# Modulation blocks of a two-layer hybrid trunk: from the first group's retention into its projections and scan, with x loaded ahead of the first blocks

## The chip, the cores and the metric

One Trainium2 chip, all 8 cores, one program. Each core takes six segments of 256 tokens: cores 0 to 3 take one latent sequence (four segments, with its cached states) and two context requests, cores 4 to 7 six context requests each. Nothing passes between cores. The metric is the device time of the slowest core in microseconds (us).

## The reference

Two layers, each of them `trunk_layer`; `silu(c) @ w_ada[l] + b_ada[l]` gives six vectors of 1,024 per layer, which shift, scale and gate the two halves of a layer:

```python
def trunk_layer(x, mod, states, p, pos):
    sh1, sc1, g1, sh2, sc2, g2 = jnp.split(mod[:, None, :].astype(x.dtype), 6, axis=-1)
    h = rmsnorm(x, p['norm1_g']) * (1.0 + sc1) + sh1
    mix, new_states = mixer(h, states, p, pos)
    x = x + g1 * mix
    h = rmsnorm(x, p['norm2_g']) * (1.0 + sc2) + sh2
    x = x + g2 * conv_ffn(h, p)
    return x, new_states
```

`mixer` projects h once and runs three head groups on it: bidirectional retention (q, k, v, g; 384 columns each), a bidirectional SSD scan (z, xbc with a width-4 convolution, dt), and a bidirectional RG-LRU (256 channels, with gates and a convolution). Their outputs go through `w_out`. `conv_ffn` is a gated MLP of width 2,816 with a width-3 convolution. A last RMSNorm ends the trunk. Outputs are the two token arrays and the final states of the three scans. sh1 and sc1 are needed for the first norm of a layer; g1, sh2, sc2 and g2 only once the mixer's output is there.

## The kernel before

The program is written by hand for five engines, with semaphores between them (`tick`, `at`, `q.wait_ge`). A core works on two groups of segments: group 0 has four segments (1,024 tokens), group 1 two (512 tokens). The order is layer 0 group 0, layer 0 group 1, layer 1 group 0, layer 1 group 1. Each (layer, group) runs retention (`*_ret`), the merged projections with LRU and convolutions (`*_mid`), the SSD scan (`*_ssdscan`), the output projection, the second norm, and the MLP.

**Weights.** All weights pass through slots of SBUF (`wbuf`, 8 KB per partition each). A weight block ("piece") is at most 1,024 rows by 512 columns: 2 MB of f32 in HBM, 1 MB of bf16 in SBUF. The modulation matrix has twelve such blocks per layer, `("ada", 0)` to `("ada", 11)`; blocks 0 to 3 hold sh1 and sc1, 4 to 7 g1 and sh2, 8 to 11 sc2 and g2. `order` is the order of loading and `used` the order of use. A loop gives each piece the slot whose last user comes first; until the output projection of group 0 only slots 0 to 2 may be used (3 to 5 lie under other buffers; the first three pieces use them once). All loads are issued by GpSimd's own program, in `order`: `load_free(upto)` issues those whose slot's last user has rank at most `upto`, and waits on that user before each. So a call holds GpSimd until TensorE has been through these users.

**Modulation.** `pe_ada` multiplies one block with the two conditioning vectors: 32 matmuls of two columns into a few columns of a PSUM bank. `dve_mod` adds the bias. Blocks 0 to 3 of layer 0 come first of all, behind the norm's sums; those of layer 1 stand in the scan of layer 0 group 0 (one after each of the chunks 1 to 4). Blocks 4 to 11 stand in the retention of group 0: 4 after q, 5 after k, 6 and 7 after the products Ktok x Vs, and 8 to 11 in rounds 2, 5, 8, 11 of the twelve rounds of scores (L733), all in bank 7. `dve_mod(l, 4, 12, 7)` ends the retention on VectorE, and TensorE waits for it before z, which needs bank 7.

**Retention, group 0.** TensorE projects q, k, v by chunks of 128 tokens into five banks (L666); VectorE rotates q and k (L1468 to L1477, rope tables) and takes the head means out of v (L1484 to L1488); GpSimd scales v for the states (Vs, L1861). Then TensorE makes the segment states (L689), VectorE chains them (L1505 to L1520), and TensorE projects g (L702). Twelve rounds follow: scores (L717), mask on VectorE (Am, L1537), products (L745, L751), and per two rounds a variance (L724) with roots on ScalarE and the norm on VectorE (L1528, L1530).

**Projections and scan.** TensorE does lru (L769), z (L778), gates, dt, then 14 blocks x of xbc (L833), with VectorE's convolutions (L1587) and the LRU recurrences between. After `dve_ylru`, SP loads the SSD's initial states into `Z.S0` (L580), whose place was taken by LRU buffers. VectorE multiplies them by flags (L1681) and runs the chain of chunk states (L1694, L1697) with GpSimd's Vss (L1887) and TensorE's L885; then eight rounds of the scan.

**The start.** SP issues in its program's order: cT, pk, x for tokens 0 to 511 (8 DMAs), ctab, x for 512 to 1,023 (8), flags, s0lru, pkf, cmat, the rope tables (2), the retention's initial states, and x of group 1. GpSimd issues the first four blocks once pk has landed, and the next ones once x has (`ld_x01`).

## Time and profile before

| | us |
|---|---|
| median of 3 runs | 1857.47 (1857.47 to 1875.55) |
| profiled execution | 1861.87 |
| its span, slowest core (core 1) | 1860.3 |
| spans of the 8 cores | 1835.8 to 1860.3 |

The page holds the busy time of each engine (TensorE 77% of the span, VectorE 67%, ScalarE 49%, GpSimd 20%), and the chain that ended last. PE is TensorE, PEld its weight loads, DVE VectorE, ACT ScalarE, POOL GpSimd, SP the engine that only issues DMAs here. Times of rows are us from the start of core 1's span, and L123 is a line of the kernel before.

### The profile page before, as it was taken

Reading aid. Unit: us, or ns where it says so; the run is one execution under the profiler, and the core shown is the slowest. Engines: PE = TensorE matmul, PEld = TensorE weight load, DVE = VectorE, ACT = ScalarE, POOL = GpSimd, SP = SyncE. Lnnn points to the kernel's source line nnn. Section 1 sums busy time; section 2 is a strip of 40 time slices with the busy share of each in tenths; the row PEclk is TensorE's granted clock in tenths of the full one; section 3 lists DMA queues with packets and bytes.
Section 4 is the critical chain, followed back from the end, with each engine's and each line's share of the span. In section 5 each row is a group of like instructions: output and inputs, shape, how many; then the busy total and the mean of one; then the engine's idle time right before and its main releaser. Section 6 shows DMA issues by size and latency. Waiting matters only on the chain.

```text
span 1860.3 us, 29933 instructions; the slowest of 8 cores (1835.8 to 1860.3 us)
## 1 busy us (share of the span) xinstructions
PE 1431.0 (77%) x10338; PEld 945.2 (51%) x10338; DVE 1237.7 (67%) x1902; ACT 904.4 (49%) x1518; POOL 377.6 (20%) x410
## 2 busy tenths in 40 slices
PE   0666844776998988689895784467699898867987
PEld 0334532435886544348653453243588754533863
DVE  1676477837998346749865747874799934674874
ACT  1533663436555446345643367433655554633562
POOL 1442005710000200510034200571000020061000
PEclk9978976988999989799997897688899999978999
DMA  9967311363423331289736630105442334127965
GB/s 184 171 105 125 70 23 43 58 101 70 92 55 68 64 69 20 50 138 175 126 68 102 122 72 7 43 1 90 81 92 36 61 71 75 34 50 112 163 116 164
DMA packets 49956, 156.52 MB, mean 84 GB/s; under 512 B 13840, under 2 KB 21904, under 8 KB 40592
## 3 DMA queue, kind: packets, MB, share of 16 engines
q0 software_dynamic: 27072, 130.65, 41.0%
q1 hardware_dynamic: 22736, 23.96, 4.1%
q8 instruction: 86, 1.41, 0.3%
q14 instruction: 62, 0.51, 0.1%
HBM read 271.83 MB, written 13.39 MB: 153 GB/s over the span
## 4 chain that ended last, share of the span: by engine, by line
PE 35%; DVE 25%; issue 17%; DMA 8%; ACT 7%; POOL 5%; SPq 1%; DVEq 1%; POOLq 0%; ACTq 0%
PE psd L629 10%; DVE uacc L1835 10%; DMA wbuf<-wpk 6%; DVE actT L1825 5%; PE psd L998 4%; PE psd L893 4%; PE psd L666 2%; PE psd L833 2%; POOL X L1897 2%; PE psd L702 2%; PE psd L1023 2%; PE psd L769 2%; DMA xT<-xT 2%; DVE cacc L1587 2%; PE psd L778 1%
## 5 line engine op out<-in xcount | busy, mean ns | idle before, releaser
L1023 PE MATMUL psd<-h2T,wbuf 128*128 128x258 bf16 x4224 | 480.2, 275 | 33.6 <-DVE h2T L1556 28.9
L1023 PEld LDWEIGHTS psd<-h2T,wbuf 128*128 128x128 bf16 x4224 | 409.4, 98 | 105.0 <-issue 43.3
L504 POOL DMA_DIRECT2D wbuf<-wpk x168 | 90.0, 538 | 1156.7 <-PE psd L1023 495.5
L629 PE MATMUL psd<-actT,wbuf 128*128 128x512 bf16 x1056 | 243.1, 389 | 24.0 <-DVE uacc L1837 20.7
L1396 ACT ACTIVATE uacc<-psd,pk 128x512 f32<-128x512 f32 x264 | 195.8, 770 | 45.3 <-PE psd L1023 44.5
L1837 DVE SCALAR_TENSOR_TENSOR uacc<-psd,pk,uacc 128x512 f32<-128x512 f32 x264 | 198.2, 751 | 28.5 <-DVE uacc L1835 1.4
L1835 DVE SCALAR_TENSOR_TENSOR uacc<-psd,pk,uacc 128x512 f32<-128x512 f32 x264 | 196.6, 745 | 26.4 <-ACT uacc L1396 26.4
L1778 DVE SCALAR_TENSOR_TENSOR xT<-psd,modT,xT 128x512 f32<-128x512 f32 x96 | 71.8, 748 | 198.5 <-PE psd L629 115.4
L629 PEld LDWEIGHTS psd<-actT,wbuf 128*128 128x128 bf16 x1056 | 105.1, 100 | 152.8 <-issue 38.5
L1384 ACT ACTIVATE uacc<-uacc 128x512 f32<-128x512 f32 x132 | 83.4, 632 | 191.7 <-DVE uacc L1837 191.6
L893 PE MATMUL psd<-X,cmat 128*128 128x384 f32 x192 | 95.2, 656 | 39.9 <-POOL X L1897 39.9
L666 PE MATMUL psd<-wbuf,hT 128*128 128x384 bf16 x576 | 106.8, 336 | 18.2 <-ACT hT L1100 10.7
L1587 DVE SCALAR_TENSOR_TENSOR cacc<-psd,pk,cacc 128x512 f32<-128x512 f32 x126 | 92.7, 748 | 15.6 <-ACT cacc L1222 6.5
L998 PE MATMUL psd<-ycT,wbuf 128*128 128x512 bf16 x384 | 97.9, 408 | 5.7 <-ACT ycT L1332 5.7
L833 PE MATMUL psd<-hT,wbuf 128*128 128x259 bf16 x672 | 96.3, 307 | 2.8 <-ACT gi L1211 2.7
L1825 DVE TENSOR_TENSOR actT<-uacc,uacc 128x512 bf16<-128x512 f32 x132 | 90.1, 683 | 1.2 <-ACT uacc L1384 1.2
L893 PEld LDWEIGHTS psd<-X,cmat 128*128 128x128 f32 x192 | 47.2, 258 | 74.8 <-issue 65.5
L1897 POOL TENSOR_TENSOR X<-cmat,laT 128x768 f32<-128x768 f32 x48 | 77.2, 1627 | 37.7 <-PE psd L893 37.6
L666 PEld LDWEIGHTS psd<-wbuf,hT 128*128 128x128 bf16 x576 | 55.5, 101 | 52.7 <-issue 23.6
L833 PEld LDWEIGHTS psd<-hT,wbuf 128*128 128x128 bf16 x672 | 71.5, 109 | 19.6 <-issue 3.4
L1887 POOL TENSOR_TENSOR Vss<-XStok,dte 128x384 bf16<-128x384 bf16 x48 | 43.1, 922 | 134.4 <-DVE dte L1641 127.3
L998 PEld LDWEIGHTS psd<-ycT,wbuf 128*128 128x128 bf16 x384 | 39.5, 104 | 57.9 <-issue 18.7
(218 smaller groups left out, 2111.4 us busy)
## 6 DMA issues: line engine op xcount, KB each, us to landing
wbuf<-wpk POOLq DMA_DIRECT2D x72, 1024.0 KB, 14.7
wbuf<-wpk POOLq DMA_DIRECT2D x32, 704.0 KB, 8.0
wbuf<-wpk POOLq DMA_DIRECT2D x24, 768.0 KB, 8.2
wbuf<-wpk POOLq DMA_DIRECT2D x32, 256.0 KB, 6.1
xT<-xT SPq DMA_DIRECT2D x24, 256.0 KB, 22.2
yT<-yo SPq DMA_DIRECT2D x24, 256.0 KB, 2.1
o_ssd<-Sst SPq DMA_DIRECT2D x24, 192.0 KB, 2.0
wbuf<-wpk POOLq DMA_DIRECT2D x8, 512.0 KB, 7.7
```

The lines of the kernel that those rows point to most:

```text
L629: ins = e.matmul(out=ps[bank][:, :], lhsT=wv[:, kc, :], rhs=bufs[g].actT[:, kc, tb * 512:(tb + 1) * 512], start=(kc == 0), stop=(kc == 21))
L666: ins = e.matmul(out=ps[i % 5][:, 0:384], lhsT=chunk(hT, kc, c), rhs=wv[:, kc, :], start=(kc == 0), stop=(kc == 7))
L833: ins = e.matmul(out=pair(pd[x % 3])[:, s2, 0:259], lhsT=wv[:, kc, (fc % 4) * 128:(fc % 4 + 1) * 128], rhs=hT[:, kc, 2 * p + s2, 0:259], s ...
L893: ins = e.matmul(out=ps[2 * own + half][:, 0:384], lhsT=STRICT[d], rhs=Z.X[:, d, 3 * half:3 * half + 3, :].rearrange("p a b -> p (a b)"), ...
L998: ins = e.matmul(out=ps[1 + i % 5][:, :], lhsT=wv[:, kc, :], rhs=B.ycT[:, kc, tb * 512:(tb + 1) * 512], start=(kc == 0), stop=(kc == 7))
L1023: ins = e.matmul(out=pair(pd[u % 4])[:, s2, 0:258], lhsT=wv[:, kc, j * 128:(j + 1) * 128], rhs=B.h2T[:, kc, 2 * p + s2, :], start=(kc == 0 ...
L1396: e.activation(out=ua[:], in_=pair(pd[u % 4])[:, :, 1:257], func=AF.Identity, scale=pk[:, l, wc:wc + 1], bias=pk[:, l, wb:wb + 1]).then_in ...
L1587: ins = e.scalar_tensor_tensor(out=ca[:], in0=x3[:, :, tap:tap + 256], scalar=pk[:, l, wc + tap:wc + tap + 1], in1=ca[:], op0=ALU.mult, op ...
L1825: e.tensor_tensor(out=B.actT[:, i // ntb, (i % ntb) * 512:(i % ntb + 1) * 512].rearrange("p (a b) -> p a b", a=2), in0=B.uacc[(2 * i + 1) ...
L1835: e.scalar_tensor_tensor(out=ua[:], in0=u3[:, :, 0:256], scalar=pk[:, l, wc:wc + 1], in1=ua[:], op0=ALU.mult, op1=ALU.add).then_inc(*tick( ...
L1837: e.scalar_tensor_tensor(out=ua[:], in0=u3[:, :, 2:258], scalar=pk[:, l, wc + 2:wc + 3], in1=ua[:], op0=ALU.mult, op1=ALU.add).then_inc(*t ...
L1897: ins = e.tensor_tensor(out=Z.X[:, d, :, :], in0=bc(TRI[d].unsqueeze(1), [128, 6, 128]), in1=bc(Z.la[:, d, c, :].unsqueeze(2), [128, 6, 12 ...
```

## The change

Blocks 4 to 11 leave the retention of group 0. Block 4, 5 and 6 are multiplied in the xbc loop behind blocks x = 7, 10 and 12 (bank 6, after the decays' exponentials have been read from it), block 7 at the head of the SSD scan, and blocks 8 to 11 one per chunk of the scan (bank 1); in layer 0 the four blocks of layer 1 follow in chunks 4 to 7. The order of loading follows: q, k, v, g, lru, z and both xbc pieces come ahead of ada 4. VectorE adds blocks 4 to 7 before the first product of the scan and blocks 8 to 11 after it. GpSimd's `load_free` ahead of the scan now reaches up to the use of ada 7. At the start, GpSimd issues ada 0 when ctab has landed (queued behind x's first half), ada 1 to 3 when all of x of group 0 has, and q and k when ada 0 has.

```diff
-        ADA = dict(q=(4,), k=(5,), v=(6, 7), s=(8, 9, 10, 11))
+        ADA_MID = {7: 4, 10: 5, 12: 6}
+        ADA_SCAN = {l: ([(l, p) for p in range(8, 12)] + ([(1, p) for p in range(4)] if l == 0 else [])) for l in range(L)}
...
-            ret0 = [p for n in ("q", "k", "v", "g") for p in mine(l, 0, (n,)) + ada(l, ADA.get(n, ()))] + ada(l, ADA["s"])
-            rest = mine(l, 0, ("xbc", 0), ("xbc", 1)) + (ada(1, range(4)) if l == 0 else []) + mine(l, 0, *outs, *ups, ("dn", 0), ("dn", 1))
-            order += ret0 + mine(l, 0, ("lru",), ("z",)) + rest
-            used += ret0 + mine(l, 0, ("z",), ("lru",)) + rest
+            ret0 = mine(l, 0, ("q",), ("k",), ("v",), ("g",))
+            rest = ada(l, range(7, 12)) + (ada(1, range(4)) if l == 0 else []) + mine(l, 0, *outs, *ups, ("dn", 0), ("dn", 1))
+            order += ret0 + mine(l, 0, ("lru",), ("z",), ("xbc", 0), ("xbc", 1)) + ada(l, range(4, 7)) + rest
+            used += ret0 + mine(l, 0, ("z",), ("lru",), ("xbc", 0)) + ada(l, range(4, 7)) + mine(l, 0, ("xbc", 1)) + rest
...
-                if (l, g, nm) == (0, 0, "q"):
-                    q.wait_ge(*at("dve_ada", 0, 0))
-                for piece in ADA[nm] if g == 0 and nm != "v" else ():
-                    pe_ada(q, e, l, piece, 7)
...
-            for piece in ADA["v"] if g == 0 else ():
-                pe_ada(q, e, l, piece, 7)
...
-                if g == 0 and w % 3 == 2:
-                    pe_ada(q, e, l, ADA["s"][w // 3], 7)
...
-            q.wait_ge(*(at("dve_ada", l, 4) if g == 0 else at("dve_ryt", *K, 3 * ntb - 1)))
+            if K == (0, 0):
+                q.wait_ge(*at("dve_ada", 0, 0))
+            elif g == 1:
+                q.wait_ge(*at("dve_ryt", *K, 3 * ntb - 1))
...
+                if g == 0 and x in ADA_MID:
+                    q.wait_ge(*at("act_sm", *K))
+                    pe_ada(q, e, l, ADA_MID[x], 6)
...
-            if g == 1:
+            if g == 0:
+                pe_ada(q, e, l, 7, 6)
+            else:
                 q.wait_ge(*at("dve_res2", l, 0, 10))
                 pe_unit(q, e, l, 0, 11, 7)
...
-                elif g == 1:
-                    q.wait_ge(*at("dve_res2", l, 0, 11))
+                else:
+                    q.wait_ge(*(at("dve_ada", l, 4) if g == 0 else at("dve_res2", l, 0, 11)))
...
-                if K == (0, 0) and 1 <= c < 5:
-                    pe_ada(q, e, 1, c - 1, 1)
+                if g == 0 and c < len(ADA_SCAN[l]):
+                    pe_ada(q, e, *ADA_SCAN[l][c], 1)
...
-                if (l, g) == (0, 0):
-                    q.wait_ge(*at("dve_ada", 1, 0))
+                if g == 0:
+                    q.wait_ge(*at("dve_ada", l, 8))
...
-            if g == 0:
-                dve_mod(q, e, l, 4, 12, 7)
...
+            if g == 0:
+                dve_mod(q, e, l, 4, 8, 6)
             attend(0)
...
+                if g == 0:
+                    dve_mod(q, e, l, 8, 12, 1)
...
-                if K == (0, 0) and 3 <= c < 6:
-                    load_free(q, e, rank[1, 0, ("ada", c - 3)])
+                if g == 0 and 2 <= c < len(ADA_SCAN[l]) + 1:
+                    al, piece = ADA_SCAN[l][c - 2]
+                    load_free(q, e, rank[al, 0, ("ada", piece)])
...
-            q.wait_ge(*at("ld_pk", 1))
-            load_next(q, e, 4)
+            q.wait_ge(*at("ld_tab", 0))
+            load_next(q, e, 1)
             q.wait_ge(*at("ld_x01", 7))
+            load_next(q, e, 3)
+            q.wait_ge(*at("w3", 0))
             load_free(q, e, -1)
...
-                load_free(q, e, rank[l, g, ("xbc", 0)])
+                load_free(q, e, rank[(l, 0, ("ada", 7)) if g == 0 else (l, 1, ("xbc", 0))])
```

## Rows read from the trace of the kernel before

**Rows 1.** page, the chain that ended last, share of the span
```profile
PE 35%; DVE 25%; issue 17%; DMA 8%; ACT 7%; POOL 5%; SPq 1%; DVEq 1%; POOLq 0%; ACTq 0%
```

**Rows 2.** windows: us, busy us per engine, TensorE clock, DMA share, GB/s
```profile
148.00:185.00 37.00, 22.02 (x254) 15.83 (x252) 23.88 (x27) 12.68 (x19) 9.06 (x8) 0.80 0.68 115
...
218.00:296.00 78.00, 38.42 (x284) 29.47 (x284) 60.04 (x90) 49.47 (x68) 5.71 (x8) 0.76 0.16 33
```

**Rows 3.** PE timeline, layer 0: start, us, instruction, [idle before <- releaser]
```profile
133.18 13.50 PE L702 MATMUL psd<-hT,wbuf 128*128 128x512 bf16 x48 [4.45 <-DMA wbuf<-wpk]
...
174.12 0.63 PE L751 MATMUL psd<-Qs,Sbf 128*128 128x256 bf16 x2
177.17 0.99 PE L946 MATMUL psd<-scT,wbuf 128*128 128x2 bf16 x32 [2.42 <-DMA wbuf<-wpk]
...
180.41 0.58 PE L724 MATMUL psd<-rsq,blk 128*128 128x512 bf16 x1 [0.95 <-ACT rsq L1177]
184.70 10.03 PE L769 MATMUL psd<-hT,wbuf 128*128 128x259 bf16 x64 [3.71 <-DMA wbuf<-wpk]
```

**Rows 4.** DVE timeline, layer 0, retention
```profile
102.32 0.56 DVE L1477 TENSOR_TENSOR Ktok<-rt,rt 128x384 bf16<-128x384 f32 x1
105.30 0.56 DVE L1484 TENSOR_REDUCE vm<-psd 128x6 f32<-128x384 f32 x1 [2.42 <-ACT Vtok L1154]
...
144.92 0.56 DVE L1520 TENSOR_TENSOR KVs<-KVs,Sin 128x384 f32<-128x384 f32 x1
148.22 2.36 DVE L1537 TENSOR_TENSOR Am<-psd,rmask 128x1024 bf16<-128x1024 f32 x2 [2.75 <-PE psd L717]
```

**Rows 5.** PE timeline, layer 1, first projection after the retention
```profile
1073.69 9.29 PE L769 MATMUL psd<-hT,wbuf 128*128 128x259 bf16 x64 [3.54 <-DMA wbuf<-wpk]
```

**Rows 6.** DVE timeline, layer 1, retention
```profile
984.86 0.56 DVE L1477 TENSOR_TENSOR Ktok<-rt,rt 128x384 bf16<-128x384 f32 x1
993.39 0.56 DVE L1484 TENSOR_REDUCE vm<-psd 128x6 f32<-128x384 f32 x1 [7.97 <-ACT Vtok L1154]
...
1035.15 0.56 DVE L1520 TENSOR_TENSOR KVs<-KVs,Sin 128x384 f32<-128x384 f32 x1
1037.25 2.36 DVE L1537 TENSOR_TENSOR Am<-psd,rmask 128x1024 bf16<-128x1024 f32 x2 [1.54 <-PE psd L717]
```

**Rows 7.** timeline of all engines, the start
```profile
50.88 4.27 ACT L1093 ACTIVATE sq<-xT 128x512 bf16<-128x512 f32 x8 [19.52 <-DMA xT<-xT]
...
63.20 0.18 DVE L1424 TENSOR_TENSOR modT<-psd,pk 128x32 f32<-128x32 f32 x1
...
75.94 0.56 DVE L1468 TENSOR_TENSOR rt<-psd,rope 128x384 f32<-128x384 f32 x1
```

**Rows 8.** L504: six loads; landing of that at 813.4, of two at 845
```profile
L504 POOL DMA_DIRECT2D wbuf<-wpk x6: 527/528/535, 813.4 to 845.0; - x6
...
DMA to landing us min/median/max: 22.3/22.3/22.3
...
DMA to landing us min/median/max: 17.6/20.3/22.9
```

**Rows 9.** L536: the two rope loads issued at 828
```profile
DMA to landing us min/median/max: 51.2/54.6/58.0
```

**Rows 10.** PE timeline, transposes behind block x = 10
```profile
277.75 0.38 PE L820 MATMUL psd<-identb,BCT 128*128 128x128 bf16 x4 [2.70 <-ACT Btok L1277]
```

**Rows 11.** L504: landing of a block issued alone at 262.5
```profile
DMA to landing us min/median/max: 7.6/7.6/7.6
```

**Rows 12.** L580: landing of the two SSD state loads at 290.6
```profile
DMA to landing us min/median/max: 2.4/2.4/2.5
```

**Rows 13.** L543: two 96 KB state stores issued at 133.5, beside blocks
```profile
DMA to landing us min/median/max: 13.6/14.5/15.5
```

**Rows 14.** DVE timeline, before the SSD chain
```profile
290.42 0.25 DVE L1641 TENSOR_TENSOR dte<-dtT,smT 128x96 f32<-128x96 f32 x1
...
295.51 0.95 DVE L1681 TENSOR_TENSOR Sst<-S0s,flags 128x768 f32<-128x768 f32 x1
```

## The prediction

> **What bounds the kernel now.** I read the page's chain of work first. No engine holds it: TensorE has 35%, VectorE 25%, waits for landing blocks 8% [rows 1]. So the question is which wait ends last in the stages touched, the first group's retention and what follows it, once per layer. The windows show the DMA engines 68% busy in the retention loop of layer 0 and 16% busy in its convolution loop [rows 2]: the change moves loads from the full stage to the empty one. Then the PE timeline: in layer 0 TensorE waits 4.45 us for block g, 2.42 us for ada 11 in the last round of the loop, and 3.71 us for lru [rows 3]. Layer 1 repeats them (3.54 us for lru [rows 5]) and has a longer one for v: VectorE stands idle for 7.97 us before its first mean [rows 6]. The VectorE rows say what would hold if the blocks were there: VectorE's own work ends at 102.88 (102.32 + 0.56) before v's means begin at 105.30, and its state chain ends at 145.48 before the first mask product at 148.22 [rows 4].
>
> **Part 1, retention without ada blocks (gain).** Four blocks now pass through three slots where twelve did. g is loaded when q is used and lru when k is used, both ahead of GpSimd's Vs loop; z follows that loop, xbc 0 follows g. Every step below is read from where the engine is held next, not from the wait's length.
> - v in layer 0: 105.30 - 102.88 = 2.4 us [rows 4].
> - g in layer 0: TensorE's wait is 4.45 us, but VectorE's chain is late next, so only 148.22 - 145.48 = 2.7 us [rows 3, 4].
> - ada 11 and lru in layer 0: the round before ada 11 ends at 174.75 (174.12 + 0.63), and the next product starts at 178.02 right behind ada 11's matmuls (177.17 + 0.99 us, pipelined): 3.3 us. Three earlier ada blocks stand in the loop (about 1 us of TensorE each); most of it is hidden by masks and roots, I take 0.2 each. The last variance, 180.41 + 0.58 = 181.0, moves to 177.1, and with lru landed the projections start there instead of at 184.70: 7.6 us in all [rows 3].
> - Layer 1: v 993.39 - 985.42 = 8.0; g 1037.25 - 1035.71 = 1.5; ada 11 and lru by the same steps as layer 0, 7.6 [rows 5, 6].
> Sum: 12.7 in layer 0 and 17.1 in layer 1.
>
> **Part 2, the start.** x and the tables have the DMA engines before the ada blocks. A stream of full blocks sustains one per 6.4 us: of six issues the first, at 813.4, lands after 22.3 us (835.7) and the last, at 845.0, after 22.9 us (867.9), so five more in 32.2 us [rows 8]. x's last block lands at 50.9 now [rows 7], having shared with four blocks: 50.9 - 4 x 6.4 = 25.3 us are left for x, the tables and their issue. With only ada 0 beside the second half of x it lands between 25.3 and 31.7; I take 29.5. Then ada 1 to 3 need about 2 + 3 x 6.4 us: ada 3 at 51 to 52, the modulation at 54 in place of 63.2 [rows 7]. That alone would be 9.2 us. But on SP's queue the rope tables now stand behind x in the middle of ada 1 to 3, q, k and v. The trace shows what that means: the same two rope transfers, issued at 828 under a stream of blocks, land after 51 and 58 us [rows 9], at the end of the stream. From 32, the stream is 3 x 6.4 + 3 x 0.75 x 6.4 = 33.6 us long, to 65.6; the rest of rope shares with the small lruw loads, so I put it at 70 (bounds 66.7, no starving, and 75.9, no gain). VectorE's first rotation is at 75.94 [rows 7]: gain 6, bounds 0 and 9.
> The Trainium skill, "DMA: Bandwidth & Descriptors", section "Queues, rings and completion order", says each DMA engine goes round the queues that have work, a whole packet (typically 9 to 17 descriptors) per turn. If that held for these rows, rope's 128 descriptors per engine would need some 8 to 14 turns, about ten to fifteen microseconds and not 58; the row speaks for one or two descriptors per turn.
>
> **Part 3, the projections (cost).** ada 4, 5, 6 stand after blocks 7, 10 and 12 of the xbc loop, about 0.9 us of TensorE each. VectorE's convolutions set this stage (60 of 78 us busy, TensorE 38) [rows 2], so one of them at most reaches it: 0.9 us. It lies under the next cost, as do the waits for `act_sm` and the addition for blocks 4 to 7.
>
> **Part 4, the scan's start (cost, and the term that decides).** Loads go out in order of freed slots: ada 7 when ada 5 is used, which stands behind the transposes of block 10 at 277.75 [rows 10], so at about 279.1; a lone block takes 7.6 us [rows 11], so it lands at 286.7. Before that ada 8 is issued (ada 6 used), and ada 9 (xbc 1 used) and ada 10 (ada 7 used) follow within 3 us. Three blocks are then queued: 286.7 + 3 x 6.4 = 305.9. In just this time SP fetches the SSD initial states, which it can't do earlier, since their place is taken by the LRU buffers until `dve_ylru`, about 290.5. Today no block is under way and they land in 2.4 us [rows 12], ahead of VectorE's need at 295.51 [rows 14]. Under the stream: rope's rate (2,048 rows in 58 us) gives 256 rows 7.3 us plus start, and the store of the LRU states is queued ahead of them: 301 at best; the ret states of 96 KB take 13.6 to 15.5 us under blocks [rows 13], so 304 to 306; at the latest they land with the stream's end, 306.6. I take 306, nearest to the two like-sized transfers. All of the state chain, the scan and GpSimd's products hang on it: 306 - 295.5 = 10.5 us, 21 in two layers; bounds 5 and 13 each.
> GpSimd is also held in this place until ada 7 is used. Its first Vss waits for `dve_dte` at 290.42 [rows 14]; with ada 7 used at about 288 the hold is just hidden, and would be hidden under the states anyway. In the scan the ada blocks (eight and four) stand in TensorE's idle, one per round, as four do already, and each slot is asked for again only after rounds of more than a block's 6.4 us: nothing, at most 1 us each for the four new ones in layer 1.
>
> **Sum.** 6 + 12.7 + 17.1 - 21 = 14.8 us gained. The profiled execution took 1861.9 us (span 1860.3), so 1847.1 by its own clock. It stands 4.4 above the median of the three runs, 1857.5; from the median the forecast is 1842.7.
>
> **The rivals.**
> - **The states come in time** (small transfers slip between blocks). For it: 2.4 us alone, and 384 KB is little. Against: rope and the ret states. It gives 35.8 - 1.8 = 34.0 gained, or 1823. Chance 0.22. By the Trainium skill, in the section named in part 2, it would be the case: 16 descriptors per engine are two turns.
> - **Slower: the blocks come slower than 6.4 us in the convolution loop**, as all cores load at once there. One chain of slots (ada 5, ada 7, ada 10) feeds it. It decides from where the states are 17.9 us late per layer (35.8 / 2), that is blocks of 8.9 us. At 10 us, ada 6 lands at 284.5, ada 7 at 294.5, the states at 324.5: 29 late, 58 - 35.8 = 22 lost, or 1880. For it: no row shows all cores streaming in just this place. Against: the stream of [rows 8]. Chance 0.07.
> - **The start gains nothing or loses**, since ada 1 to 3 now wait for x and rope for them: 6 to 8 less, or 1850. Chance 0.13.
> - **Forecast**: 0.58, own range 1834 to 1852.
>
> **Numbers.** 1843 us, range 1820 to 1857: it takes in the first and third rival. About 1% (18.6 us) is what a measurement can tell. Faster by over 1% (below 1839) comes from the first rival and the fast end of the forecast, 0.22 + 0.15; slower only from the second and stray mishaps, 0.07; the rest 0.56.
>
> **What would show it.** Right: no wait of TensorE for g, v or lru in the retention; the first mask product straight behind the state chain; projections at about 7.6 us after less loop. S0 landings of 13 to 17 us in place of 2.4, and VectorE idle before its first Sst, released by that DMA. Rope landing near 70 with modulation near 54. Wrong: S0 at 2 to 5 us; or TensorE waiting for ada blocks in the xbc loop; or modulation later than 63.

## The result, and the profile after

The changed kernel isn't faster. Its time is 1.0076 of the kernel before, with a 95% interval of 1.0051 to 1.0102 (20 executions of each, those in which a whole die was held at a lower clock left out). Timed twice more on later occasions, the same kernel stood at 1.0029 [1.0005, 1.0052] and 1.0023 [1.0006, 1.0039]: about 0.25%, or 5 us, slower is what came each time, and some 0.5% more came only at the first measurement. The prediction was 1843 us, 0.8% faster.

| | us |
|---|---|
| first measurement: changed / before, medians of all 20, none left out | 1877.8 / 1867.55 |
| later ones, medians of the executions that the ratio rests on | 1863.6 / 1860.4 and 1863.4 / 1859.6 |
| profiled execution of the changed kernel | 1871.73 (span 1870.2) |

First the view of the cores of the profiled execution, four of the eight.

```profile
core: us from the first to the last instruction, mean granted TensorE clock
core 0: 1844.3 us, clock 0.893
core 1: 1858.2 us, clock 0.885
...
core 4: 1870.1 us, clock 0.869
core 5: 1870.2 us, clock 0.865
```

Cores 4 and 5 are the slowest and have the lowest clock. The windows of one stretch, the MLP of layer 0 group 1, show where (us, busy us of TensorE, weight loads, VectorE, ScalarE, GpSimd, then granted clock, DMA share, GB/s); core 5 first, then core 1:

```profile
801.00:923.00 122.00, 118.09 (x799) 86.44 (x797) 89.12 (x130) 58.19 (x83) 9.80 (x19) 0.81 0.81 137
926.00:963.00 37.00, 37.00 (x142) 15.31 (x141) 19.98 (x43) 25.39 (x41) 2.65 (x5) 0.81 0.72 125
```

```profile
801.00:923.00 122.00, 114.51 (x850) 83.54 (x849) 94.84 (x149) 66.01 (x99) 12.69 (x25) 0.95 0.89 157
926.00:963.00 37.00, 37.00 (x183) 17.63 (x182) 19.55 (x36) 18.67 (x30) 6.84 (x5) 1.00 0.53 98
```

On core 5 the granted clock is 0.81, between its two usual levels of 0.5 (1.2 GHz) and 1 (2.4 GHz); core 1 has 0.95 and 1.00 there, full clock but for two stretches of 6.8 us at 0.5. From the MLP's start to the next q projection it takes 146.1 us, core 1 127.0 us. So core 1, which kept the clock, is the one to compare with the rows of before, which are core 1's too. The same line has a number one to seven lower or higher than in the rows of before.

The chain of work, answering to [rows 1], has less DMA (5% against 8%) and more TensorE. It is core 5's, so its share of TensorE holds the stretch at 0.81 too:

```profile
PE 40%; DVE 25%; issue 16%; ACT 7%; DMA 5%; POOL 5%; SPq 1%; DVEq 1%; ACTq 0%; POOLq 0%
```

The load of the DMA engines moved as intended: on core 1, against 0.68 and 0.16 in [rows 2], the retention loop and the convolution stage now show 0.22 and 0.43 (the last column but one):

```profile
136.00:171.00 35.00, 20.72 (x133) 13.69 (x132) 26.85 (x32) 11.90 (x18) 6.94 (x5) 0.85 0.22 43
201.00:283.00 82.00, 43.10 (x422) 34.01 (x418) 59.69 (x89) 50.03 (x69) 9.50 (x14) 0.71 0.43 72
```

The PE timeline of the retention of layer 0, then its DVE timeline, and PE in layer 1, for [rows 3 to 5]:

```profile
122.04 12.84 PE L697 MATMUL psd<-hT,wbuf 128*128 128x512 bf16 x48
...
169.91 0.38 PE L719 MATMUL psd<-rsq,blk 128*128 128x512 bf16 x1 [0.94 <-ACT rsq L1178]
170.14 5.53 PE L762 MATMUL psd<-hT,wbuf 128*128 128x259 bf16 x48
```

```profile
140.13 0.56 DVE L1521 TENSOR_TENSOR KVs<-KVs,Sin 128x384 f32<-128x384 f32 x1
140.61 2.35 DVE L1538 TENSOR_TENSOR Am<-psd,rmask 128x1024 bf16<-128x1024 f32 x2
```

```profile
1057.96 0.38 PE L719 MATMUL psd<-rsq,blk 128*128 128x512 bf16 x1 [0.94 <-ACT rsq L1178]
1058.28 3.96 PE L762 MATMUL psd<-hT,wbuf 128*128 128x259 bf16 x34
```

No row of the retention waits for a block any more: g (L697) has no bracket, the first mask (L1538) stands right behind the state chain, and the LRU projections (L762) right behind the last variance, at 170.14 in place of 184.70. In layer 1 they do so too, and v's means follow the rotations without a wait, which answers to [rows 6].

The start, for [rows 7]; core 1, all engines:

```profile
31.48 4.27 ACT L1094 ACTIVATE sq<-xT 128x512 bf16<-128x512 f32 x8 [9.86 <-DMA xT<-xT]
59.90 0.19 DVE L1425 TENSOR_TENSOR modT<-psd,pk 128x32 f32<-128x32 f32 x1 [16.04 <-PE psd L947]
...
72.64 0.56 DVE L1469 TENSOR_TENSOR rt<-psd,rope 128x384 f32<-128x384 f32 x1
```

And the scan's start, for [rows 12, 14]: the landing of the four loads of states (two per layer) and who waited for them; then VectorE, then TensorE.

```profile
L581 SPq DMA_DIRECT2D S0s<-s_ssd x4: 339/459/584, 275.3 to 1164.2; - x4
...
  DVE Sst L1680: 25.8, 2
...
DMA to landing us min/median/max: 13.2/16.2/18.5
```

```profile
275.46 4.83 DVE L1586 SCALAR_TENSOR_TENSOR cacc<-psd,pk,cacc 128x512 f32<-128x512 f32 x6
294.29 0.96 DVE L1680 TENSOR_TENSOR Sst<-S0s,flags 128x768 f32<-128x768 f32 x1 [13.99 <-DMA S0s<-s_ssd]
```

```profile
272.14 0.94 PE L947 MATMUL psd<-scT,wbuf 128*128 128x2 bf16 x32 [1.36 <-DMA wbuf<-wpk]
277.38 0.80 PE L886 MATMUL psd<-Vss,Btok 128*128 128x192 bf16 x4 [4.30 <-POOL Vss L1890]
...
310.91 1.62 PE L894 MATMUL psd<-X,cmat 128*128 128x384 f32 x2 [0.93 <-POOL X L1900]
```

VectorE is free at 280.3 (275.46 + 4.83) and stands until 294.29; over both layers it stands for 25.8 us. The states that took 2.4 us now take 13.2 to 18.5. TensorE also waits 1.36 us for ada 7 (L947), which costs nothing, since the first Vss comes later.

The first instruction of each stage on TensorE gives the whole account for core 1 (durations in us; the last column is the prediction's):

| stage | before | after | change | predicted |
|---|---|---|---|---|
| to the first q projection | 70.0 | 66.7 | -3.3 | -6 |
| L0 retention, lru, z | 148.0 | 134.5 | -13.5 | -12.7 |
| L0 xbc, convolutions | 74.7 | 76.2 | +1.5 | 0 |
| L0 chunk states to scan | 19.9 | 33.5 | +13.6 | +10.5 |
| L0 scan | 70.6 | 72.2 | +1.6 | 0 |
| to the q projection of layer 1 | 573.6 | 574.8 | +1.2 | 0 |
| L1 retention, lru, z | 149.4 | 131.4 | -18.0 | -17.1 |
| L1 xbc, convolutions | 74.5 | 76.7 | +2.2 | 0 |
| L1 chunk states to scan | 19.9 | 31.3 | +11.4 | +10.5 |
| L1 scan | 70.0 | 72.4 | +2.4 | 0 |
| the rest | 589.7 | 588.5 | -1.2 | 0 |
| sum | 1860.3 | 1858.2 | -2.1 | -14.8 |

34.8 us are gained (36.0 with the last row) and nearly all are given back. This is one execution of one core; the section on why the prediction was wrong has all cores.

### The profile page after: what moved, and what is told of

Read it like the earlier page. It is cut to its first block, busy times and chain, and to the rows that moved or that the text cites. A ratio compares the mean times of both kernels' runs of the same rounds, so it can differ in the third digit from the quotient of the medians.

```text
span 1870.2 us, 29942 instructions; the slowest of 8 cores (1844.3 to 1870.2 us)
## 1 busy us (share of the span) xinstructions
PE 1450.3 (78%) x10338; PEld 953.3 (51%) x10338; DVE 1240.7 (66%) x1904; ACT 902.5 (48%) x1518; POOL 376.0 (20%) x410
## 4 chain that ended last, share of the span: by engine, by line
PE 40%; DVE 25%; issue 16%; ACT 7%; DMA 5%; POOL 5%; SPq 1%; DVEq 1%; ACTq 0%; POOLq 0%
PE psd L630 11%; DVE uacc L1838 8%; PE psd L1024 6%; PE psd L999 5%; PE psd L894 4%; DVE actT L1828 4%; POOL X L1900 3%; PE psd L667 3%; PE psd L829 2%; DMA rope<-rope 2%; DMA S0s<-s_ssd 2%; PE psd L774 1%; DVE cacc L1586 1%; DVE uacc L1840 1%; DMA wbuf<-wpk 1%
## 5 line engine op out<-in xcount | busy, mean ns | idle before, releaser
L1024 PE MATMUL psd<-h2T,wbuf 128*128 128x258 bf16 x4224 | 491.8, 279 | 31.0 <-DVE h2T L1555 28.9
L1024 PEld LDWEIGHTS psd<-h2T,wbuf 128*128 128x128 bf16 x4224 | 415.9, 99 | 107.4 <-issue 40.5
L630 PE MATMUL psd<-actT,wbuf 128*128 128x512 bf16 x1056 | 250.5, 398 | 21.8 <-DVE uacc L1840 18.6
L1397 ACT ACTIVATE uacc<-psd,pk 128x512 f32<-128x512 f32 x264 | 195.3, 768 | 76.2 <-PE psd L1024 76.0
L1586 DVE SCALAR_TENSOR_TENSOR cacc<-psd,pk,cacc 128x512 f32<-128x512 f32 x126 | 92.7, 747 | 19.2 <-ACT cacc L1223 10.1
L1900 POOL TENSOR_TENSOR X<-cmat,laT 128x768 f32<-128x768 f32 x48 | 77.2, 1627 | 33.6 <-PE psd L894 33.5
L886 PE MATMUL psd<-Vss,Btok 128*128 128x192 bf16 x96 | 18.5, 345 | 79.4 <-DVE Sst L1696 48.7
L999 PEld LDWEIGHTS psd<-ycT,wbuf 128*128 128x128 bf16 x384 | 39.7, 104 | 59.6 <-issue 24.7
```

The costliest lines, as they stand in the source:

```text
L630: ins = e.matmul(out=ps[bank][:, :], lhsT=wv[:, kc, :], rhs=bufs[g].actT[:, kc, tb * 512:(tb + 1) * 512], start=(kc == 0), stop=(kc == 21))
L999: ins = e.matmul(out=ps[1 + i % 5][:, :], lhsT=wv[:, kc, :], rhs=B.ycT[:, kc, tb * 512:(tb + 1) * 512], start=(kc == 0), stop=(kc == 7))
L1024: ins = e.matmul(out=pair(pd[u % 4])[:, s2, 0:258], lhsT=wv[:, kc, j * 128:(j + 1) * 128], rhs=B.h2T[:, kc, 2 * p + s2, :], start=(kc == 0 ...
L1397: e.activation(out=ua[:], in_=pair(pd[u % 4])[:, :, 1:257], func=AF.Identity, scale=pk[:, l, wc:wc + 1], bias=pk[:, l, wb:wb + 1]).then_in ...
L1586: ins = e.scalar_tensor_tensor(out=ca[:], in0=x3[:, :, tap:tap + 256], scalar=pk[:, l, wc + tap:wc + tap + 1], in1=ca[:], op0=ALU.mult, op ...
L1900: ins = e.tensor_tensor(out=Z.X[:, d, :, :], in0=bc(TRI[d].unsqueeze(1), [128, 6, 128]), in1=bc(Z.la[:, d, c, :].unsqueeze(2), [128, 6, 12 ...
```

## The experiments

Ratios are those to the kernel before, timed beside it on the same chip, each with its 95% interval. Times beside them are medians of the executions that the ratio rests on. Theory A is that the account above is the whole of it; theory B, that the stretch at clock 0.81 belongs to the change.

### The states ahead of the stream

```diff
-                load_free(q, e, rank[(l, 0, ("ada", 7)) if g == 0 else (l, 1, ("xbc", 0))])
+                load_free(q, e, rank[(l, 0, ("ada", 5)) if g == 0 else (l, 1, ("xbc", 0))])
...
                 ins.then_inc(*tick("pool_Vss", *K, n))
+                if g == 0 and n == 1:
+                    q.wait_ge(*at("ld_s0", l, g, "ssd", 1))
+                    load_free(q, e, rank[l, 0, ("ada", 7)])
```

> The changed kernel with one thing altered: GpSimd issues only ada 7 ahead of the SSD scan, and ada 8, 9 and 10 not before the SSD initial states have landed (behind its second Vss of the scan). Theory A (the late states give back the gain): the states land in 2 to 4 us instead of 15 to 17, the first scan work comes 12 to 13 us earlier in each layer, and every core ends 24 to 27 us earlier than in the changed kernel: undisturbed cores at 1820 to 1835 in place of 1844 to 1860, ratio to the kernel before near 0.985 to 0.99. Theory B (the loss is the stretch at granted clock 0.81 that a pair of cores shows in the MLP of layer 0, group 1, 17 us on that pair, and it comes in most executions of the changed kernel): the cores without it gain as in A, but the slowest pair still stands 15 to 20 us above the others, and the time is 1850 to 1860, ratio 0.992 to 1.0. Theory C (the blocks of ada 8 to 10, issued later, are late in the scan): no gain, VectorE or TensorE waits for them, ratio about 1.005.

Measured: 0.9989 [0.9979, 0.9998], 1857.5 us. It is some 7 us faster than the changed kernel and not the 25 of theory A. The ratio lies in theory B's range, but its sign is absent: no core of the profiled execution has a clock under 0.879 or a span over 1854.2. The wait had moved: the states landed in 2.3 to 2.6 us, then this (stores of the chain's states, L586, and VectorE in the chain of core 1):

```profile
  DVE Sst L1693: 9.7, 1
...
DMA to landing us min/median/max: 8.7/11.1/13.9
```

```profile
303.89 0.96 DVE L1693 TENSOR_TENSOR Sst<-Sst,smT 128x768 f32<-128x768 f32 x1 [9.71 <-DMA o_ssd<-Sst]
```

The chain's buffers rotate by three, so an early step waits for the store of the one three back. Taking the stream off the load laid it onto the store, and on core 1 the scan began 2.4 us earlier in layer 0 and 4.6 in layer 1 (31.1 and 26.7 us behind the chunk states, against 33.5 and 31.3).

### The stream behind the chain

Ada 8 to 10 behind the last of the eight Vss:

```diff
-                load_free(q, e, rank[(l, 0, ("ada", 7)) if g == 0 else (l, 1, ("xbc", 0))])
+                load_free(q, e, rank[(l, 0, ("ada", 5)) if g == 0 else (l, 1, ("xbc", 0))])
...
-            if g == 1:
-                load_free(q, e, rank[l, 0, ("dn", 5)])
+            load_free(q, e, rank[l, 0, ("dn", 5) if g == 1 else ("ada", 7)])
```

> The changed kernel, but ada 8, 9 and 10 are issued only behind the last of GpSimd's eight Vss of the scan, so that neither the states' loads nor the stores of the chain states lie under them. In e1_states_first the states landed in 2.3 us, but the first stores of the chain took 12.5 to 13.9 us under the three blocks, VectorE waited 9.71 us for one of them, and the scan began only about 3 us earlier than in the changed kernel. Theory A (every small transfer on whose landing the chain hangs pays for the stream): now the scan begins 19.9 us after the first product of the chunk states, as in the kernel before, 11 to 13 us earlier per layer than in the changed kernel; 1830 to 1840, ratio 0.985 to 0.990. Theory B (the blocks come too late for the scan, ada 8 issued at about 295 and needed at about 306): TensorE waits for ada blocks in the first chunks, most of the gain is lost again, ratio 0.996 to 1.0. Theory C (something else in the chain is slow, GpSimd's products against VectorE's for instance: VectorE's first state product took 4.32 us in place of 0.96): the scan begins 23 us or more after the first product, ratio 0.990 to 0.995.

Measured, on four executions: 0.9866 [0.9848, 0.9883], 1835.4 us, against 1.0029 of the changed kernel on the same occasion: 1.6 points, about 30 us, as theory A has it and neither B nor C. The rows of core 1 (loads of states, VectorE, TensorE):

```profile
DMA to landing us min/median/max: 2.4/2.4/2.5
```

```profile
280.58 0.95 DVE L1680 TENSOR_TENSOR Sst<-S0s,flags 128x768 f32<-128x768 f32 x1
```

```profile
277.75 0.80 PE L886 MATMUL psd<-Vss,Btok 128*128 128x192 bf16 x4 [6.17 <-POOL Vss L1890]
...
298.57 4.18 PE L894 MATMUL psd<-X,cmat 128*128 128x384 f32 x6 [1.88 <-POOL X L1899]
```

From chunk states to scan it is 20.8 us, on every core and in both layers. The blocks are issued about 24 us later (on core 1 ada 8 at 293.8 in place of 269.5), and still the view of the waits shows none of TensorE for a block in either scan. Over the cores of the profiled executions (22 of the changed kernel without the stretch at 0.81, 16 of this one) the mean span falls by 23.9 us, and the two stages from chunk states to scan give 23.0 of them. The slowest core gained some 5 us more than that. A second measurement, beside the last experiment:

> e6_stream_after_chain as it is, beside e11_group1_x_later, for their difference and for a second measurement of the ratio: 0.985 to 0.988 expected. The first measurement rests on four executions (1834.1 to 1837.8).

Measured, on three executions: 0.9872 [0.9854, 0.9889]. This version beats both kernels.

### Two blocks in place of three

As above, but with `("xbc", 1)` in place of `("ada", 5)`, so that ada 8 and 9 still go ahead.

> A smaller dose: ada 8 and 9 are issued ahead of the chain as in the changed kernel, ada 10 only behind the last Vss. Theory A (the landing of the states is the end of the stream that is queued ahead of them): with one block less they land about 6 us earlier, in 8 to 11 us instead of 15 to 18, the scan begins 5 to 7 us earlier per layer than in the changed kernel, and the time stands about halfway between the changed kernel and e6_stream_after_chain. Theory D (a transfer's delay doesn't depend on how many blocks are queued): same as the changed kernel. Theory E (one block's room is enough): same as e6_stream_after_chain.

Measured: 0.9934 [0.9920, 0.9947], 1848.7 us: between 1863.6 and 1835.4, 53% of the way. On core 3 the states land a little later than the 8 to 11 us expected:

```profile
DMA to landing us min/median/max: 11.5/11.9/12.2
```

The scan of layer 0 begins 25.9 us after the chunk states (median of the cores) against 32.9 and 20.8. Each block queued ahead has its price; theories D and E fall.

### Packets in turn

> The changed kernel with ada 8, 9 and 10 each loaded by four DMAs of 1,024 columns in place of one of 4,096, so that their packets have 2 KB in place of 8 KB; order, slots and times of issue stay. The DMA records of the changed kernel show that while both GpSimd's and SP's queue have work, their packets alternate one for one: 85 packets of 8 KB and 85 of 64 bytes in 278 to 282 us, 83 and 83 in 286 to 290. The states are 256 packets behind the 128 packets of 64 bytes of the LRU states' store: 384 packets, which at one for one is exactly the three blocks of 128 packets queued. Theory F (turns are counted in packets): with quarter packets the 384 turns let only 768 KB pass instead of 3 MB, the states land 4 to 7 us after their issue in place of 16 to 18, and the time comes within 5 us of e6_stream_after_chain, or 3 to 8 us above it where the first stores of the chain still meet the stream: 1835 to 1845. Theory G (the small transfers end with the stream for another reason, shares by bytes or by transfers): the states still land with the last block, 1860 to 1866. Either way GpSimd's nine more issues per layer cost it about 5 us, which delays its Vss only where they lie ahead of it.

```diff
-                e.dma_start(out=wbuf[s][:, 0:nk * ncols], in_=wpk_d[pl][:, off:off + nk * ncols]).then_inc(*tick(f"w{s}", i, by=16))
+                cuts = 4 if pname[0] == "ada" and pname[1] in (8, 9, 10) else 1
+                w = nk * ncols // cuts
+                for j in range(cuts):
+                    key = (i,) if j == cuts - 1 else (i, j)
+                    e.dma_start(out=wbuf[s][:, j * w:(j + 1) * w], in_=wpk_d[pl][:, off + j * w:off + (j + 1) * w]).then_inc(*tick(f"w{s}", *key, by=16))
```

The view of the DMA queues in a stretch of 4 us (packets, MB, share of 16 engines' time), for the changed kernel (timed again, core 1, 278 to 282 us) and for this one (core 0, 282 to 286 us), here with the landing of its states. q0 is GpSimd's queue, q1 SP's. A packet of this view is one row: 8 KB of a block, 1.5 KB of the states, 64 bytes of the LRU states' store.

```profile
q0 software_dynamic: 87, 0.58, 101.9%
q1 hardware_dynamic: 87, 0.01, 2.9%
```

```profile
q0 software_dynamic: 241, 0.43, 75.7%
q1 hardware_dynamic: 231, 0.32, 27.9%
```

```profile
DMA to landing us min/median/max: 8.2/9.2/10.2
```

87 packets against 87, though they carry 0.58 MB and 0.01 MB; and with quarter packets 241 against 231, now 0.43 and 0.32 MB. (Of the 87 of GpSimd's queue 71 have 8 KB; 16 have 4 bytes each, so the 85 of 8 KB in the expectation were too many.) The packets in order of time show that the turns are single ones: in the first stretch each of the 87 of SP's queue is followed within 7 ns by one of GpSimd's, and never more than two of one queue follow each other over the 16 engines. The states land in 8.2 to 10.2 us in place of the 15.6 to 17.9 of the changed kernel (core 1, third measurement), and not in the 4 to 7 expected. The ratio is 0.9956 [0.9937, 0.9974], 1850.5 us: 13 us better than the changed kernel, but short of the 1835 to 1845 expected. Theory F has the direction and the pairing right, G falls; the size was too hopeful. In the stretch shown a block's packet of 2 KB takes 0.23 us of an engine and one of the states 0.08, where an 8 KB packet took 0.92 (0.74 in 286 to 290 us, with 0.10 for one of the states beside it), so a pair is about three times shorter and not four. The scan begins 24.6 to 26.8 us behind the chunk states, against 20.8 with the stream behind the chain. The stores of the chain have next to no part in that: they land in 2.1 to 4.7 us on core 0, and VectorE waits 0.5 us for one.

The second run moves the small store of the LRU states behind the loads of the states on SP's queue.

> The changed kernel with one DMA moved on SP's queue: the store of the LRU states (8 KB, 128 packets of 64 bytes) is issued behind the loads of the SSD initial states instead of ahead of them. Theory F (turns are counted in packets): the states have 256 turns ahead of them in place of what is left of 384; the store's packets go one for one with 8 KB packets, at about 85 per 4 us, so up to 128 turns or 6 us are saved where the store is still under way when the states are issued. In the changed kernel it is issued 5 us before the states and about 15 to 28 of its packets are through by then, so 4 to 5 us earlier per layer: 1854 to 1857. Theory G (8 KB of store is nothing beside 384 KB of states): no change, 1861 to 1866.

```diff
-                e.dma_start(out=olru_d[l, :, seg0:seg0 + nseg, :], in_=B.lru.lst[:]).then_inc(*tick("out_lru", l, g, by=16))
                 if g == 0:
                     q.wait_ge(*at("dve_ylru", l, g))
                 for d in range(2 if g == 0 else 0):
                     e.dma_start(out=B.ssd.S0[:, d, :], in_=s0ssd_d[l, d]).then_inc(*tick("ld_s0", l, g, "ssd", d, by=16))
+                e.dma_start(out=olru_d[l, :, seg0:seg0 + nseg, :], in_=B.lru.lst[:]).then_inc(*tick("out_lru", l, g, by=16))
```

Measured: 1.0019 [1.0010, 1.0028], 1861.9 us: within the interval of the changed kernel, a miss for F's number and in G's range. The two loads on core 1, then the store:

```profile
DMA to landing us min/median/max: 12.6/15.3/18.0
```

```profile
DMA to landing us min/median/max: 17.6/17.6/17.6
```

The first load gained 3 us on that of the changed kernel (15.6), the second none (17.9), and the state product needs both. The store landed with it: they all ended with the stream, whatever their order. The packets say where F's sum went wrong. The states' first one stands 4.1 us behind their issue (in the version with the stream behind the chain, 0.9 us), and the 256 then take 13.8 us, about 19 in each us, where the expectation had the turns begin at the issue. So pairing one for one is shown, but a count of the packets ahead gives a landing only together with that first delay. What the delay under a stream comes from stays open.

### The start

> The changed kernel with the start of the kernel before: GpSimd issues the first four blocks once pk has landed, and the next ones once x has. Theory A (the start gained its 5 to 6 us): all cores end up to 6 us later than in the changed kernel, ratio to the kernel before 1.008 to 1.012. Theory B (with x first the cores come through the start in step, and this is what brings the stretch at granted clock 0.81): the pair with lower clock becomes as rare as in the kernel before and the time falls to 1858 to 1865, ratio 0.998 to 1.003. Rival C (the start plays no part in either): ratio 1.006 to 1.009 as with it.

```diff
-            q.wait_ge(*at("ld_tab", 0))
-            load_next(q, e, 1)
-            q.wait_ge(*at("ld_x01", 7))
-            load_next(q, e, 3)
-            q.wait_ge(*at("w3", 0))
+            q.wait_ge(*at("ld_pk", 1))
+            load_next(q, e, 4)
+            q.wait_ge(*at("ld_x01", 7))
             load_free(q, e, -1)
```

Measured: 1.0038 [1.0023, 1.0052], on five executions. It meets none of the three ranges, of which A's and C's had been set against the 1.0076 that did not come again. The changed kernel stands at 1.0029 and 1.0023, so the new start is worth 1 to 1.5 thousandths, 2 to 3 us; the intervals overlap.

> Both at once: the changed kernel with the start of the kernel before and with ada 8, 9 and 10 issued only once the SSD initial states have landed. Theory A (costs add): 24 to 27 us less than the kernel with the old start alone, ratio 0.988 to 0.993. Theory B with the start as the trigger: this is the kernel in which neither loss remains, 1835 to 1840, ratio 0.987 to 0.990, and the pair at lower clock is rare. Theory B with a trigger elsewhere (denser retention or scan): a pair still 15 to 20 us above the others, ratio 0.995 to 1.0.

Measured: 1.0001 [0.9991, 1.0012] against 0.9989 with the new start: again 2 us, with touching intervals. It is a miss for all three: the states' order alone gives 7 us and not 24 to 27, for the reason seen above, and no pair stands 15 us above the others in the profiled execution (1840.7 to 1855.7).

> The kernel before with the new start alone (x ahead of the first modulation blocks; all other blocks stay where they were). Theory A (the start gains what the first rotation gains): 5 to 6 us less, ratio 0.997. Theory B (the start brings the stretch at lower clock): a pair of cores 15 to 20 us above the others in most executions, 1870 to 1877, ratio 1.006 to 1.01. Rival C (the gain is given back within the retention, where GpSimd's block loads set the pace): ratio 1.000, with the first rotation 6 us earlier and the LRU projections at the same time as before.

Measured: 0.9996 [0.9982, 1.0010]. Without the rest the new start gives nothing to the slowest core, which is rival C. Its rows show more than was expected. The first LRU projection in this kernel, core 0, then core 1; for the kernel before, core 0 (core 1 is in [rows 3], 184.70):

```profile
184.00 3.38 PE L769 MATMUL psd<-hT,wbuf 128*128 128x259 bf16 x15 [3.77 <-DMA wbuf<-wpk]
...
174.42 10.20 PE L769 MATMUL psd<-hT,wbuf 128*128 128x259 bf16 x64 [3.30 <-DMA wbuf<-wpk]
```

```profile
177.82 9.44 PE L769 MATMUL psd<-hT,wbuf 128*128 128x259 bf16 x62 [5.92 <-DMA wbuf<-wpk]
```

In both kernels one core of each of the pairs read (0 and 1, 2 and 3) comes out of the retention 7 to 11 us ahead of its neighbour, and the slower one comes at 184 to 185 with either start. Here core 1 was ahead, there core 0.

### x of group 1 later

On top of the version with the stream behind the chain:

```diff
+                sp_ret(q, e, l, g, B.ret, seg0, nseg)
                 if (l, g) == (0, 0):
                     for kc in range(8):
                         e.dma_start(out=xT[:, kc, 1024:1536], in_=xT_d[kc * 128:(kc + 1) * 128, 1024:1536]).then_inc(*tick("ld_x1", kc, by=16))
-                sp_ret(q, e, l, g, B.ret, seg0, nseg)
```

> e6_stream_after_chain with one more load taken out of a full stretch: the eight DMAs of x of group 1 (1,024 packets of 2 KB, first needed by the norm of group 1 after the MLP of group 0) stand on SP's queue behind the stores of the retention states instead of ahead of them. In the changed kernel they are under way from 35 to 80 us, beside ada 1 to 3, q and k, and the packets of the two queues alternate there too (104 packets of each in 64 to 68 us). Theory F (each small packet takes a turn from a block): ada 3 lands 3 to 6 us earlier, the modulation and the q projection too, and all that follows; ratio 0.983 to 0.985. Theory G (the blocks have their own pace of 6.4 to 7 us at the start, whatever runs beside them): no change, ratio 0.986 to 0.988. A rival with a loss: in the retention they meet other loads or the stores of states and hold VectorE, ratio above 0.988.

Measured: 0.9854 [0.9839, 0.9869], beside 0.9872 [0.9854, 0.9889]: no difference that this can tell. The packets in 48 to 52 us, with x later, then without, and the landing of the two rope loads with x later:

```profile
q0 software_dynamic: 77, 0.61, 92.2%
q1 hardware_dynamic: 77, 0.02, 3.5%
```

```profile
q0 software_dynamic: 87, 0.69, 100.4%
q1 hardware_dynamic: 86, 0.02, 4.0%
```

```profile
DMA to landing us min/median/max: 6.8/25.0/43.1
```

One for one either way: rope's 2,048 small packets fill SP's turns while ada 1 to 3 load, and ada 3 lands at 57.5 and 55.8 us. The turns were full without x. The ratio lies between F's range and G's, and the earlier landing of ada 3 that F asks for did not come.

### The changed kernel again

> The changed kernel as it is, timed again beside the others. Theory A (the mechanism alone makes the loss: the late states take back what retention gains, and the start adds 3 to 6 us): with old start it stood at 1.0038 of the kernel before, with the new one it should stand at 1.001 to 1.003, about 1863 to 1866. Theory B (a stretch at granted clock 0.81 belongs to the changed kernel): 1875 to 1878 and ratio 1.007 to 1.009 as first measured, with a pair of cores 15 us above the others at a mean clock of 0.865 to 0.875.

> The changed kernel as it is, a third time, for the part of the first result that the later one did not show (1.0076 against 1.0029). If the stretch of granted clock 0.81 comes by chance in a part of the executions of the changed kernel: 1.002 to 1.005, with one or two executions in ten above 1870. If it belongs to this kernel on every chip: 1.006 to 1.009, with most executions above 1870.

Measured: 1.0029 [1.0005, 1.0052] and 1.0023 [1.0006, 1.0039]: theory A's numbers. Above 1870 us were 11 of the 13 executions counted at first, and 3 of the 20 of these two; of the kernel before, 3 of 13 at first and none of 76 later. So the clock's part hangs on the occasion at least as much as on the kernel. In these executions of the changed kernel the cores above 1870 us, mostly neighbours, have mean clocks of 0.862 to 0.882, the others 0.869 to 0.896; that each of them had a stretch at 0.81 is shown for the profiled one alone. They came more often with the changed kernel each time, on the later occasions by few cases (2 of 9 against 0 of 15, 1 of 11 against 0 of 26). What starts it stays open: no run here takes the clock apart from the rest.

## Why the prediction was wrong

Three steps failed. The late states were sized at 10.5 us a layer and cost 13.1 and 11.8 (means over the cores). The ada blocks in the xbc loop were put at nothing and cost 1.6 us in each layer. And the sum of core 1 was taken for that of the slowest of eight. That the late states would be the great cost, and where, was right.

- **The retention** (12.7 + 17.1 = 29.8 us predicted): right, 31.5 on core 1. All named signs are there: no wait of TensorE for g, ada or lru; the mask behind the chain; the LRU projections 0.2 us behind the last variance's start, where they stood 4.3 us behind it.
- **The start** (6 us): off in size, 3.3 on core 1, 2 to 3 by the experiments. x landed at 31.5 where 29.5 was taken, and ada 1 at 44.8, 12.9 us behind its issue, where 2 + 6.4 were allowed; so the modulation, forecast at 54, stands at 59.9 on core 1. The rope loads landed 40.4 and 43.5 us after their issue on core 5, near 70 as forecast, but 6.4 and 7.0 us after on core 1, ahead of the blocks, which then came the later. The two sides of that choice differ by core.
- **The late states** (10.5 us per layer, bounds 5 to 13): the mechanism and the place were right, the size was too small: 13.6 and 11.4 on core 1. The mis-sized step is "Three blocks are then queued: 286.7 + 3 x 6.4 = 305.9", 19.2 us from ada 7's landing to the stream's end: on core 1 ada 7 landed at 272.0 and ada 10 at 294.0, 22.0 us, 9.1 of them for the first. The landings of ada 7, issued at 263.04, and of the three behind it:

```profile
DMA to landing us min/median/max: 9.0/9.0/9.0
...
L505 POOL DMA_DIRECT2D wbuf<-wpk x3: 527/527/530, 269.5 to 273.6; - x3
...
DMA to landing us min/median/max: 11.6/16.7/20.4
```

The second load of the states landed at 294.2. That it would land with the stream's end was right.
- **"It lies under the next cost"**: the ada blocks in the xbc loop were costed at nothing behind the late states. Every kernel with them shows 75.2 to 77.1 us for this stage on all cores of layer 0, in the kernel before it was 74.6 or 74.7. The version with the stream behind the chain has it too (75.3 to 77.1) with the late states gone, so it isn't a part of their wait. On core 1 it is 1.5 and 2.2 us.
- **The scan** ("nothing, at most 1 us each for the four new ones in layer 1"): 1.6 and 2.4 us on core 1. Cores differ here by 3 us without the change (69.3 to 72.5 in layer 0). Over all cores the mean is 71.1 before and 70.5 after in layer 0, 70.3 and 72.4 in layer 1: nothing for the first, and 2 us for the four new blocks, which were allowed 4 and summed as nothing. Two us in one place are near what these traces can tell.
- **The slowest core**: the sum was made for core 1 and taken for the maximum over eight. Core 1 is of the slower kind. In the kernel before, of each two neighbours (0 and 1, 2 and 3, and so on) one ends some 19 us ahead: by 10 us or more in 296 of the 304 pairs of its 76 later executions. The even core of the pair is ahead in 152 of the 304. The slower ones end at 1855.9 (median), the faster at 1837.4. In the changed kernel, 20 executions, it is 1858.2 and 1852.8. So the slower ones lost 2 us and the faster 15, since they waited less for blocks, mostly in the retention, and had less to get back, while the late states charge both the same. The means of the profiled executions (us; both layers together, the changed kernel's from 22 cores of three executions):

| stages | before, slower cores | before, faster cores | changed |
|---|---|---|---|
| start | 70.1 | 69.4 | 65.5 |
| retention, lru, z | 296.5 | 282.2 | 267.3 |
| xbc, convolutions | 149.4 | 149.2 | 152.6 |
| chunk states to scan | 39.7 | 39.7 | 64.6 |
| scan | 141.8 | 141.0 | 143.0 |
| the rest | 1161.0 | 1157.2 | 1161.4 |
| sum | 1858.5 | 1838.8 | 1854.4 |

The four slower cores of that one execution before lie 2.6 us above their kind's median; against the median the typical core of the changed kernel (1856.5) gained nothing on them. That eight cores alike reach a higher maximum than four do would give the rest, from there to 1863.4 against 1860.5; this is argued, not tried.
- **The rivals.** "The states come in time" had 0.22 and is refuted by every kernel that has the stream ahead of the states. By the Trainium skill, "DMA: Bandwidth & Descriptors", section "Queues, rings and completion order", a DMA engine takes a whole packet of typically 9 to 17 descriptors from one queue before it turns to the next; the packets of the views here are single rows. Equal counts (87 against 87, 241 against 231) would fit such batches too, since a block, the store and each load of the states are all 8 packets per engine; so would the landings. The order of the packets would not: in the changed kernel's stretch of 278 to 282 us they take single turns. The measurement decides here. The prediction's working by this rule left a part out: it counted the turns of rope and of the states, but not the blocks' turns between them. An estimate from the 9 descriptors of the Trainium skill's page and the 0.74 us that an 8 KB packet takes here makes such a turn 6.7 us. Then rope's 8 to 14 turns would last over 50 us and not "ten to fifteen". And behind one such turn the states would come later than VectorE's need, 5 us behind their issue, so the rule does not speak for "in time" either. The "slower" rival (blocks of over 8.9 us) was the wrong reason for the right sign: the first block of the stream took 9.1 us, the next ones 6.8 and 6.0, and it was the account of all terms that came out near zero. Nor does its bound of 8.9 us follow from its own steps: with ada 6 issued at 274.5 and five blocks one behind the other, as it has them at 10 us, 17.9 us late is reached at 7.8 us a block.

Together on core 1 of the profiled execution: start 2.7 short, states 4.0 more, convolutions 3.7, scan 4.0, retention 1.7 better: 12.7 of the 14.8 us gone.

## What to carry to other kernels

A small load or store on which a chain hangs cost here, beside queued large loads, about what was queued, though on another queue: hold the stream until the last such transfer is out, not only the first. Look for what takes the freed place (here the store behind the load), and issue the stream where only late users need it. And make a sum for each kind of core whose span differs, not for the slowest alone: a gain in a stage where the cores differ is worth less to the fast ones, a cost is charged to all.

## What was unexpected of the hardware

- The packets of GpSimd's and SP's queues go one for one over a core's DMA engines, whatever their size (87 and 87 with 0.58 and 0.01 MB, one by one in order of time), so cutting the large ones to a quarter halves the wait of the small (15.6 to 17.9 us, then 8.2 to 10.2).
- A small transfer's first packet comes 4.1 us behind its issue under a stream of blocks, and 0.9 us without one.
- Neighbouring cores part company where loads set the pace: with the ada blocks in the retention one of two leaves it 7 to 10 us ahead (177.82 and 184.70; 184.00 and 174.42), and which one differs between executions (at the end of the span the even one is ahead in 152 of 304 pairs). With the blocks out of it, core 1 starts the LRU projections at 170.14 without a wait.
- TensorE's granted clock can stand at 0.81, between 0.5 and 1, for 159 us on a core in the middle of its MLP, while a core with the same program has 0.95 and 1.00 there; the stage took 19 us longer (146.1 against 127.0).
